# Compression of sampled rows: four-token gathers, 32x32 block turns on VectorE, and first-layer weights laid out to match

### What is the reference?

```python
D_MODEL = 1024
DEC_BATCH = 8
PAST_LEN = 2048
PAGE_SIZE = 128
HEAD_DIM = 64
KV_HEADS = 3
CMP_BLOCK = 32
CMP_STRIDE = 16
CMP_HID = 2 * HEAD_DIM
...
def _compress(kv, w1, pe, w2):
    B, L = kv.shape[0], kv.shape[1]
    n_str = -(-L // CMP_STRIDE)
    span = CMP_BLOCK // CMP_STRIDE
    n_cmp = n_str - span + 1
    kv = jnp.pad(kv, ((0, 0), (0, n_str * CMP_STRIDE - L), (0, 0), (0, 0), (0, 0)))
    ch = kv.reshape(B, n_str, CMP_STRIDE, 2, KV_HEADS, HEAD_DIM)
    pre = 0.0
    for m in range(span):
        sl = slice(m * CMP_STRIDE, (m + 1) * CMP_STRIDE)
        a = jnp.einsum('bnjkgd,jkdh->bnkgh', ch, w1[sl]) + jnp.einsum('jkd,jkdh->kh', pe[sl], w1[sl])[:, None, :]
        pre = pre + a[:, m:m + n_cmp]
    comp = jnp.einsum('bnkgh,khd->bnkgd', jax.nn.gelu(pre), w2)
    cend = jnp.arange(n_cmp) * CMP_STRIDE + (CMP_BLOCK - 1)
    return comp, cend

...
    past_cmp = cache_cmp[page_table].reshape(DB, past, 2, KV_HEADS, HEAD_DIM)
    comp, cend = _compress(jnp.concatenate([past_cmp, kvc], axis=1), w1, pe, w2)
```

### What does the change do?

- A sequence's rows are gathered in pieces of four tokens (6 KB), four indirect DMAs a sequence in place of one, onto partitions in the order that a partition is (quarter of the stride, stride within a block of 32); the row numbers come from another selection matrix. The first sequence comes in eight indirect DMAs of two tokens a row in place of two.
- One VectorE transpose in 32x32 blocks per step, reading every second element, writes `xt` in its final place; TensorE's transposes and the copies from PSUM are gone. Partitions of `xt` now hold (quarter of the stride, half of the channels), and `w1`, `w_both` and the position vectors are laid out to match. The prompt's rows are turned in the same way by two VectorE transposes.
- The two differences are one VectorE operation, with their signs turned; the sums alternate between two sets of PSUM banks.
- Small loads are issued by ScalarE's queue; the load of the adaLN weights waits for the second sequence; position vectors, position sums and pool history come between steps; the adaLN blocks, their turn and the prompt's normalisation come one to three sequences later, and the copies of compressed keys move from VectorE to ScalarE.

```diff
 
-    cmp_rows = cache_cmp_kv.rearrange("l n (s j) k g d -> (l n s) (j k g d)", j=ST)
-    half_rows = cache_cmp_kv.rearrange("l n (s j) k g d -> (l n s) (j k g d)", j=ST // 2)
+    QT = ST // 4
+    quad_rows = cache_cmp_kv.rearrange("l n (s j) k g d -> (l n s) (j k g d)", j=QT)
+    pair_rows = cache_cmp_kv.rearrange("l n (s j) k g d -> (l n s) (j k g d)", j=QT // 2)
     slc_rows = cache_slc_kv.rearrange("l n (s j) k g d -> (l n s) (j k g d)", j=4)
 
...
+        pe_vec = at("pe_vec", [PER, 4 * d], R_HT + 17408)
         c_rows = at("c_rows", [NB, D], R_HT + 1024)
         c_silu = at("c_silu", [NB, D], R_HT + 1024 + 4 * D)
-        w1 = at("w1", [P, 2 * JP, 2, HID], R_W1)
-        caches = [at(f"cache{u}", [P, ST, KV], R_X + u * ST * KV * 4) for u in range(2)]
+        w1 = at("w1", [P, 2, QT, 2, 2, HID], R_W1)
+        caches = [at(f"cache{u}", [P, 4, QT, KV], R_X + u * ST * KV * 4) for u in range(2)]
         NXT = 3
         NCE = NSTR // 2
         xt = [at(f"xt{n}", [P, 2 * G, 2, NCE], R_D + n * 2 * G * P * 4) for n in range(NXT)]
-        xd = [at(f"xd{n}", [P, 2, 2 * G, NCE], R_D + (NXT + n) * 2 * G * P * 4) for n in range(2)]
+        xd = [at(f"xd{n}", [P, 2 * G, 2, NCE], R_D + (NXT + n) * 2 * G * P * 4) for n in range(2)]
         hid = at("hid", [P, 2, G, NC], R_KV)
         both_sums = at("both_sums", [P, 2, G, NCE], R_KV + 3072)
-        w_both = at("w_both", [P, JP, 2, HID], R_KV + 6144)
+        w_both = at("w_both", [P, QT, 2, 2, HID], R_KV + 6144)
+        sel_half = at("sel_half", [n_pages, 2, P], R_KV + 14336)
+        cmp_f = at("cmp_f", [P, 4, DB], R_KV + 15360)
+        cmp_i = at("cmp_i", [P, 4, DB], R_KV + 15488, I32)
+        half_i = at("half_i", [P, 2, 4], R_KV + 15616, I32)
+        row_f = at("row_f", [P, 3], R_KV + 15648)
...
-        xp = at("xp", [PSTR, ST, KV], R_X)
-        xpt = at("xpt", [P, JP, 2 * G, PSTR], R_X + ST * KV * 4)
+        xp = at("xp", [P, QT * KV], R_X)
+        xpt = at("xpt", [P, 2, QT * 2 * G, PSTR], R_X + ST * KV * 4)
...
-        ADA_AT = {JP + 2: 0, JP + 3: 1, JP + 7: 2, 2 * JP: 3, 2 * JP + 5: 4, 2 * JP + 6: 5}
-        ADA_TURN = 3 * JP
+        ADA_AT = {2 * JP + 1: 0, 2 * JP + 2: 1, 3 * JP + 2: 2, 3 * JP + 3: 3, 4 * JP + 5: 4, 4 * JP + 6: 5}
+        ADA_TURN = 5 * JP
+        ADA_STEP = {k: n for n, k in ADA_AT.items()}
+        LAYER_AT = 4
+        SUM_BANKS = ((3, 4, 5), (0, 1, 2))
+        VEC_LOADS = 11
+
+        def layers_before(n):
+            return sum(1 for b in range(DB) if (b + 1) * JP + LAYER_AT < n)
+
         NZ = len(Z_BLOCKS) * (NT + 1)
         Z_LEAD = 2
...
             def gather_cache(b):
 
-                pool.indirect_dma_start(
-                    out=caches[b % 2][:].rearrange("p j c -> p (j c)"), out_offset=None, in_=cmp_rows,
-                    in_offset=bass.IndirectOffsetOnAxis(ap=stride_i[:, b:b + 1], axis=0),
-                ).then_inc(cache_in[b % 2], 16)
+                for n in range(4):
+                    pool.indirect_dma_start(
+                        out=caches[b % 2][:, n].rearrange("p j c -> p (j c)"), out_offset=None, in_=quad_rows,
+                        in_offset=bass.IndirectOffsetOnAxis(ap=cmp_i[:, n, b:b + 1], axis=0),
+                    ).then_inc(cache_in[b % 2], 16)
...
@@ -550,16 +569,20 @@
             select(ident[:], ident[:], [[-1, P]], 0, 1, ALU.not_equal, 1.0)
             pool.drain().then_inc(ident_made, 1)
             pool.wait_ge(strides_made, 1)
-            halves = quad_i[:, 0, 0:2]
             for half in range(2):
-                own_step.done(pool.tensor_scalar(halves[:, half:half + 1], stride_f[:, 0:1], 2.0, float(half), ALU.mult, ALU.add))
+                own_step.done(pool.tensor_scalar(half_i[:, half, :], cmp_f[:, :, 0], 2.0, float(half), ALU.mult, ALU.add))
             for half in range(2):
-                pool.indirect_dma_start(
-                    out=caches[0][:, half * ST // 2:(half + 1) * ST // 2].rearrange("p j c -> p (j c)"), out_offset=None,
-                    in_=half_rows, in_offset=bass.IndirectOffsetOnAxis(ap=halves[:, half:half + 1], axis=0),
-                ).then_inc((cache_in[0], half_in)[half], 16)
-            pool.wait_ge(cache_in[0], 16)
-            pool.wait_ge(half_in, 16)
+                for n in range(4):
+                    pool.indirect_dma_start(
+                        out=caches[0][:, n, half * QT // 2:(half + 1) * QT // 2].rearrange("p j c -> p (j c)"), out_offset=None,
+                        in_=pair_rows, in_offset=bass.IndirectOffsetOnAxis(ap=half_i[:, half, n:n + 1], axis=0),
+                    ).then_inc((cache_in[0], half_in)[half], 16)
+            own_step.done(pool.memset(sel_page[:], 1.0))
+            select(sel_page[:], sel_page[:], [[1, P]], 0, -PPS, ALU.is_ge, 0.0)
+            select(sel_page[:], sel_page[:], [[-1, P]], PPS - 1, PPS, ALU.is_ge, 0.0)
+            pool.drain().then_inc(sel_page_made, 1)
+            pool.wait_ge(cache_in[0], 64)
+            pool.wait_ge(half_in, 64)
...
             for b in range(2, DB):
-                pool.wait_ge(pairs_turned[1], (b - 1) * JP)
+                pool.wait_ge(rows_turned, (b - 1) * JP)
                 gather_cache(b)
-                if b == 4:
+                if b == DB - 1:
                     pool.wait_ge(rstd_made, 1)
                     for t in range(NT + 1):
                         rows = P if t < NT else NS
...
-            w1_rows = phi_w1.rearrange("l (c j) k d h -> j k d (l c) h", j=2)
+            w1_rows = phi_w1.rearrange("l (m q j) k (c e) h -> (l m) q c (j k) (e h)", m=2, q=4, e=2)
             for part in range(2):
+                some = slice(part * QT, (part + 1) * QT)
                 for m in range(2):
-                    some = slice(m * JP + part * JP // 2, m * JP + (part + 1) * JP // 2)
-                    for j in range(2):
-                        for k in range(2):
-                            sp.dma_start(w1[j * d:(j + 1) * d, some, k, :], w1_rows[j, k][:, some]).then_inc(phi_in[part], 16)
-            vec_load(w2[:], phi_w2.rearrange("l k h d -> h (l k) d"))
-            vec_load(c_rows[0:1, :], c_prompt)
-            vec_load(c_rows[1:NB, :], c_sample)
-            r = 0
-            for src, n in ((b_ada, 3 * KC), (norm_w, KC), (gn_pool, PW // P), (gn_nsa, NW // P)):
...
+            sp.wait_ge(cache_in[1], 64)
             n_ada = 3 * D // 512
             for n in range(n_ada + len(IN_BLOCKS)):
                 if n >= 2:
@@ -722,7 +727,7 @@
                 c0, width = (n * 512, 512) if n < n_ada else IN_BLOCKS[n - n_ada]
                 src = (w_ada if n < n_ada else w_in)[0, :, c0:c0 + width]
                 sp.dma_start(wcols[n % 2][:, :, 0:width], src.rearrange("(c p) n -> p c n", p=P)).then_inc(wcols_in[n % 2], 16)
-                if n == 1:
...
                     sp.dma_start(new_cmp_s[0].rearrange("b t k g d -> (b t) (k g d)"),
                                  cmp_new[0:NS, NT, :]).then_inc(stored, 16)
                     sp.wait_ge(cmp_stored, 16)
-                    sp.dma_start(xp[:].rearrange("p j c -> p (j c)"),
-                                 new_cmp_p[0, 0].rearrange("(s j) k g d -> s (j k g d)", j=ST)).then_inc(xp_in, 16)
+                    quads = new_cmp_p[0, 0].rearrange("(s q j) k g d -> q s (j k g d)", q=4, j=QT)
+                    for q in range(4):
...
-            pe.matmul(ps[:, 1, 0:DB + 1], sel_page[:], page_f[:], start=True, stop=True).then_inc(turned_small, 1)
+            for half in range(2):
+                last = pe.matmul(ps[:, 7, half * (DB + 1):(half + 1) * (DB + 1)], sel_half[:, half], page_f[:], start=True, stop=True)
+            last.then_inc(turned_small, 1)
+            pe.wait_ge(sel_page_made, 1)
+            pe.wait_ge(strides_made, 1)
+            pe.matmul(ps[:, 7, 0:DB + 1], sel_page[:], page_f[:], start=True, stop=True).then_inc(strides_turned, 1)
...
@@ -885,101 +918,66 @@
                                      start=True, stop=True)
                 last.then_inc(comp_sum, 1)
 
-            def turn_step(n):
+            def add_step(n):
 
                 b, s = divmod(n, JP)
-                if s == 0:
-                    pe.wait_ge(cache_in[b % 2], b // 2 * 16 + 16)
-                if n == JP // 2:
-                    pe.wait_ge(half_in, 16)
-                for j in range(2):
-                    if 2 * n + j >= 3:
-                        pe.wait_ge(pairs_out[1 - j], n + j + 1)
-                    for c in range(KV // P):
-                        last = pe.transpose(ps[:, (2 * n + j) % 3, c * P:(c + 1) * P],
-                                            caches[b % 2][:, 2 * s + j, c * P:(c + 1) * P], ident[:])
-                    last.then_inc(pairs_turned[j], 1)
-
-            def add_step(n):
-
-                b, s = divmod(n, JP)
+                j, half = divmod(s, 2)
+                first, both, third = SUM_BANKS[b % 2]
                 if b == 0:
-                    pe.wait_ge(phi_in[s // (JP // 2)], 16 * 8)
```

(204 more changed lines are left out.)

225 lines of the change are left out of this document (130 added, 95 removed).

### What does the profiler show before the change?

One profiled execution on the slowest core, in us unless ns is written; L12 is line 12 of the kernel. 1 busy time (PEld: TensorE's weight loads), 2 busy tenths in 40 slices (PEclk: granted clock), 3 DMA queues, 4 the chain that ended last, 5 costly groups with the idle time before them and its releaser, 6 DMA issues.

```text
span 796.1 us, 15366 instructions
## 1 busy us (share of the span) xinstructions
PE 733.7 (92%) x6223; PEld 535.8 (67%) x6223; DVE 418.1 (53%) x920; ACT 296.4 (37%) x796; POOL 113.3 (14%) x181
## 2 busy tenths in 40 slices
PE   2989999999979999999986999998999999989995
PEld 2957899999965778755654666666676767754441
DVE  2855768888860242213474566665444444443534
ACT  1433644444450011201264466563333333652411
POOL 2400044000000000000197111021111111000000
PEclk9979999999999999999998899999999999979998
DMA  8998882233000500220167600002376666322121
GB/s 244 306 381 282 325 322 96 107 125 151 1 1 0 137 29 27 83 83 0 40 244 322 256 1 2 2 2 94 101 245 233 231 238 233 141 95 65 53 93 40
DMA packets 37865, 108.09 MB, mean 136 GB/s; under 512 B 5923, under 2 KB 21330, under 8 KB 36515
## 3 DMA queue, kind: packets, MB, share of 16 engines
q1 hardware_dynamic: 31891, 56.77, 21.1%
q0 software_dynamic: 5904, 50.33, 17.0%
HBM read 101.80 MB, written 11.55 MB: 142 GB/s over the span
## 4 chain that ended last, share of the span: by engine, by line
PE 77%; DVE 7%; ACT 4%; POOL 4%; issue 3%; POOLq 0%; ACTq 0%; DVEq 0%
PE ps L923 14%; PE ps L1104 8%; PE ps L1102 8%; PE ps L1419 7%; PE ps L1249 6%; PE ps L899 5%; PE ps L1330 3%; PE ps L1314 2%; PE ps L1179 2%; PE ps L1262 2%; PE ps L1130 2%; PE ps L1154 2%; ACT probs L1621 2%; PE ps L1275 2%; DVE top L2063 1%
## 5 line engine op out<-in xcount | busy, mean ns | idle before, releaser
L923 PE MATMUL ps<-xd,w 128*128 128x192 f32 (+1 forms) x512 | 93.7, 327 | 0.1
L923 PEld LDWEIGHTS ps<-xd,w 128*128 128x128 f32 x512 | 85.3, 192 | 0.4 <-DVE xd L1775 0.4
L1104 PE MATMUL ps<-wcols,hT 128*128 128x384 f32 (+1 forms) x192 | 66.9, 509 | 3.0 <-issue 3.0
L899 PE MATMUL ps<-ident,cache 128*128 128x128 f32 x384 | 55.3, 284 | 13.4 <-DMA cache<-in_cache_cmp_kv,quad_i 11.3
L1249 PE MATMUL ps<-zw,hT 128*128 128x256 f32 x256 | 63.5, 388 | 3.1 <-ACT z_gate L1658 2.2
L1102 PE MATMUL ps<-hT,wcols 128*128 128x288 f32 x256 | 64.7, 410 | 0.0
L1434 ACT COPY xt<-ps 64x384 f32<-64x384 f32 x64 | 30.2, 472 | 82.2 <-PE ps L899 81.9
L899 PEld LDWEIGHTS ps<-ident,cache 128*128 128x128 f32 x384 | 47.1, 147 | 19.8 <-issue 18.6
L1621 ACT ACTIVATE probs<-ps,peak 128x512 f32<-128x512 f32 (+3 forms) x96 | 49.8, 526 | 22.4 <-DVE peak L1970 21.9
L1104 PEld LDWEIGHTS ps<-wcols,hT 128*128 128x128 f32 x192 | 36.9, 195 | 30.4 <-issue 15.3
L1970 DVE TENSOR_REDUCE peak<-ps 128x2 f32<-128x1024 f32 (+3 forms) x48 | 39.5, 823 | 33.8 <-PE ps L1133 33.8
(11 more groups left out here) (336 smaller groups left out, 1185.0 us busy)
## 6 DMA issues: line engine op xcount, KB each, us to landing
wcols<-in_w_ada SPq DMA_DIRECT2D x6, 2048.0 KB, 16.3
win_rows<-in_state_win_kv SPq DMA_DIRECT2D x8, 768.0 KB
out<-in_state_win_kv SPq DMA_DIRECT2D x1, 6048.0 KB
zw<-in_w_in SPq DMA_DIRECT2D x4, 1024.0 KB, 6.1
wcols<-in_w_in SPq DMA_DIRECT2D x2, 1536.0 KB, 6.3
w_o<-in_w_out SPq DMA_DIRECT2D x1, 3072.0 KB, 11.6
w<-in_phi_w SPq DMA_DIRECT2D x16, 128.0 KB, 7.7
x_rows<-in_x_prompt SPq DMA_DIRECT2D x1, 2048.0 KB, 28.9
```

The costliest lines, as they stand in the source:

```text
L899: last = pe.transpose(ps[:, (2 * n + j) % 3, c * P:(c + 1) * P], caches[b % 2][:, 2 * s + j, c * P:(c + 1) * P], ident[:])
L923: last = pe.matmul(out, w[:, k, :], x[:, k * G:(k + 1) * G, 0:width], start=(s == 0 and k == 0), stop=(s == JP - 1), skip_group_check=True)
L1104: last = pe.matmul(ps[:, job_bank[j], 0:width], hT[:, c, t * P:(t + 1) * P], w[:, c, col:col + width], **flags)
```

### How long did it take before?

| what | value |
|---|---|
| measured, median of 3 runs | 799.2 us (795.11 to 801.87) |
| profiled execution, span | 796.1 us |
| TensorE matmul busy | 733.7 us (92%) |
| VectorE busy | 418.1 us (53%) |
| ScalarE busy | 296.4 us (37%) |
| GpSimd busy | 113.3 us (14%) |
| mean granted TensorE clock | 0.971 of full |

### Faster or slower?

Change in run time: -3.9%.

The changed kernel takes 766.7 us (median of 4 runs, 766.47 to 769.87), the kernel before 799.07 us (median of 4, 795.11 to 801.87). The ratio is 0.9605, 95% interval 0.9566 to 0.9644: faster by 4%, 32 us by the medians. The profiled execution has a span of 767.9 us against 796.1 us.

A forecast was written before the change was run, and what follows sets the result against it. TensorE was taken to bound the compression of the sampled sequences and still set the pace at 1.94 us a step, VectorE nearly tying. 799 - 42 - 2.5 + 3 gives about 757 us, with 743 to 773 holding 8 times in 10.

The forecast's parts named there:

- The saving of 42 us: Compression steps of the sampled sequences: 384 transposes leave TensorE, 1.94 us a step is left, 64 x 0.66 = 42 us saved.
- The other side: Compression steps: reading every second element doubles VectorE's 0.94 us transpose, step 2.83 us, about 811 us; slower by over 1%: 0.03.
- The gathers: Sampled sequences: four issues plus landing, 13 to 18 us, sometimes just fail to fit a sequence's time; 2 to 6 us lost.
- The start: At the kernel's start: eight gather issues in place of two, 1 to 2 us more.
- The small work: Position vectors between the first two sequences, now inside the steps: give back about the start's 1 to 2 us.
- The prompt: Prompt's turn, on a TensorE-bound stretch: gives up 48 transposes of 32 columns, 1.3 to 5.3 us, 2.5 taken.

### Why was the prediction right in its range and 10 us short?

**What made the kernel faster.** TensorE was fully busy in the 64 steps that compress the sampled sequences, and of the 2.60 us of a step six transposes took 0.66. With the transposes on VectorE a step takes 1.94 us, and from the first step to the last it is 165.5 us in place of 205.3. This is the main cause of the measured 32 us (799.07 to 766.73, ratio 0.9605): with six transposes put back on TensorE in 32 of the 64 steps, all else as in the changed kernel, these steps took 2.60 us again and the kernel 786.2 us, ratio 0.987, 18 to 21 us more. Doubled for all 64 steps that is an estimate of 37 to 42 us, more than the 32 us measured; the losses below took the rest.

**The saving of 42 us.** The prediction took 64 times 0.66 us, on the ground that VectorE, at an estimated 1.9 us a step, would stay just under TensorE's 1.94. Both held, but for five steps (below). The 32x32-block transpose of 768 elements a partition took 0.975 us (0.94 had been taken from another place of the kernel), and the subtraction of twice the width 0.92 us (0.95 had been estimated). The Trainium skill, "VectorE: DVE Perf Modes", section "The three transpose paths", says that VectorE transposes in 32x32 blocks only and not a whole 128x128 tile; that is what the gathers in four pieces and the new order of the weights make up for. No run here tries another layout.

**The other side.** The strongest way to a slower kernel was that the stride of two elements doubles the transpose. It costs 4% (0.975 us against 0.940 for the same size read without a step).

**The gathers.** The prediction set 2 to 6 us aside because four issues and a landing might not fit in a sequence's shorter time. This step failed: the term is zero. A sequence took about 21 us and not the bare 15.5 (165.5 us for 63 steps, with the second layers and the adaLN blocks in them), and after the first sequence no wait of VectorE ended with a gather. In the changed kernel, idle time ahead of the instructions on the cache buffers from 40 to 160 us, by what ended it:

```profile
its engine sat idle before it (us, times) until:
  DVE xt L1766: 77.6, 5
  PE ps L940: 25.2, 14
  issue: 6.7, 19
```

The waits here are GpSimd's for VectorE and VectorE's for TensorE. The median landing was 8.2 us in place of 12.3, for pieces of a quarter of the size; the prediction had added the landing of a whole sequence to the four issues.

**The start.** 1 to 2 us were set down for eight issues in place of two. Measured are 6.5 us (first sum matmul at 18.4 and 25.0 us; 5.7 us in a second trace of the changed kernel), and this is the term that was most undersized. The issues follow each other 1.25 us apart, not 0.94, because 0.30 us lie between two, and the prediction did not look at what else stood behind them in order: a small page-number matmul at the head of TensorE's queue waited for a selection matrix that GpSimd makes after all eight (written by 18.6 us; the wait ended at 24.4 us, with the drain behind it). With that matmul moved behind the first two steps the first sum matmul came at 21.15 us; only 1 to 2 us of this were left at the last step, and the time of 766.5 us (ratio 0.9632) was no better that the runs could show. The other 2.7 us lie ahead of that: VectorE's wait for the first half of the rows ended at 20.1 us, where TensorE's had ended at 15.6.

**The small work.** Position vectors and history, moved from between two sequences to between the steps, were said to give back about what the start costs. With them put back in one place the way from step 0 to step 63 was 3.3 to 3.5 us longer and the kernel took 772.1 us, ratio 0.9694. That is somewhat more than had been set down for it, but the start cost 6 us and not 1 to 2.

**What was not in the sum.** First, GpSimd's normalisation of the prompt's rows, 14.2 us, which the change moves into the seventh sequence. While it runs, most of VectorE's subtractions (four of five) take 1.9 to 2.0 us in place of 0.92, and a step 2.8 us in place of 1.94. With the same work on ScalarE the subtraction took 0.92 us throughout, the five steps that had been hit took 3.8 us less together, and the way from step 0 to step 63 was 4.4 to 4.7 us shorter; the kernel took 765.2 us, ratio 0.9608, so in the whole time these 4 us did not show. With that and the moved page-number matmul together the last step started 6.0 us earlier and the kernel took 762.8 us beside 767.9, intervals of the ratios overlapping.

In the kernel before, beside the same work of GpSimd, two of eight subtractions of half the size took 0.81 and 0.77 us in place of 0.56, and the steps they lay in stayed at 2.60 us: VectorE had time to spare. Now that it is nearly as long in a step as TensorE, it had none.

The Trainium skill, "SBUF — State Buffer", section "Who interferes with whom", states that a VectorE instruction with two SBUF inputs contends with a GpSimd instruction that reads SBUF, and its section "SBUF: two separate sides" that whichever starts first has the shared ports for the whole instruction while the other is blocked. By that rule the subtraction can be hit and the transpose, with one input, not: in this the trace agrees (2.0 against 0.92 us; 0.96 us, as ever), and a subtraction with one input in PSUM kept its 0.54 us. In size and in number it does not: the multiplications take 2.84 us each and the subtraction lost 1.1 us, and six of the eight smaller subtractions of the kernel before were not hit (one of GpSimd's multiplications there took 3.36 us).

Second, a wait that came with the change and was in no term: the copies of the compressed keys, now on ScalarE, push its copy of the compressed values back, and ahead of the fifth adaLN block TensorE waited for that.

```profile
119.68 3.04 PE L888 MATMUL ps<-wcols,cs_wide 128*32 128x512 f32 x16 [1.65 <-ACT comp_v L1505]
```

The wait is 1.65 us long in both traces of the changed kernel, where the kernel before waited 0.85 us for VectorE ahead of the same block. In this trace the 16 matmuls behind it took 3.04 us in place of 1.92, and the step 8.3 us; in the other they took 1.92 and the step 7.2. No run took this wait out.

Third, the clock. From the last wide projection matmul to the end the two kernels have the same code, and it took 408.2 us before and 413.0 and 412.9 us in two profiled executions after. In the stretch before the output projection the granted clock was 0.50 (1.2 GHz) over 16 us in a row, where the kernel before had 0.71 to 0.85 in windows of 8 us. TensorE had been idle for 2 to 3 us just ahead of it in both. But the change does not bring this about every time: the profiled execution of the version with the normalisation on ScalarE, which has all the rest of the change in it, had the kernel before's 0.85, 0.71 and 0.79 in the same windows, a mean clock of 0.974, an end part of 409.6 us and a time of 760.1 us. The changed kernel itself had a mean clock of 0.961 to 0.967 in 7 of 8 timed runs (766.5 to 769.9 us), and 0.974 in the eighth, with 760.0 us; the kernel before had 0.964 to 0.977. So executions of one and the same kernel are 6 to 10 us apart with the clock. Its one execution at the higher clock lies 34 to 37 us under those of the kernel before at 0.973 to 0.977 in the later comparisons (794.1 to 797.1 us). Why the changed kernel is mostly found at the lower one stays open.

**The prompt.** 2.5 us were taken for its 48 small transposes. The stretch of the projection blocks that holds them went from 74.3 to 73.1 us, 1.2 us less.

Together: -39.8 us from step 0 to step 63 (63 x 0.66 = 41.6 saved; the rest, 1.8 us more, holds the collision of 3.8, the wait for ScalarE and what the small work gave back), +6.5 at the start, +4.8 behind the projection, gives -28.5 for the profiled execution, and with +0.2 between step 63 and the last wide block -28.3; its span went down by 28.2. The timed median is 3 us better than that one.

### What carries over to other kernels?

When work is taken from an engine that is busy without a gap, the gain can be read from one steady step, provided that the engine which takes the work stays under what is left; add up that engine's step in the same way, and then look for what else runs on it or beside it, for it has no slack left to hide a collision. Check what stands in order behind a lengthened chain of issues: here a small matmul at the head of TensorE's queue held the first step back by 3 to 4 us, though only 1 to 2 us of that were left at the last step. And a few microseconds won in one stage can be lost in the spread of the whole time: judge them by the stage in the trace and by the whole time, and compare executions of like granted clock before a loss in unchanged code is put down to the change.

### What did the runs show of the hardware?

- A VectorE transpose of 768 fp32 elements a partition, in 32x32 blocks, takes 0.94 us densely read and 0.975 us reading every second element.
- GpSimd's multiplications by a column (1024 elements a partition, 2.84 us) made four of five two-input subtractions of VectorE beside them take 1.9 to 2.0 us in place of 0.92, and left the transposes at 0.96; GpSimd itself was not slower (2.83 to 2.88 us). Of eight such subtractions of half the size in the kernel before two were slowed (0.81 and 0.77 us in place of 0.56).
- GpSimd issues indirect DMAs 1.25 us apart: 0.94 us each and 0.30 us between.
- The same code at the end of the kernel, from the last wide projection matmul on, took 408.2 us and 409.6 us where the granted clock before the output projection was 0.85, 0.71 and 0.79 in windows of 8 us, and 412.9 to 413.0 us where it stayed at 0.50 for 16 us and more. Both patterns came after an idle time of TensorE of 2 to 3 us.
